# An expert layer's first pair: token rows fetched block by block, gate and up chunks in turn, seven refilled pieces loaded as halves

## The chip, the cores and the metric

The kernel runs on one core of one Trainium2 chip. The metric is the device time of one execution in microseconds; the time before is the median of three runs.

## The reference, cut to what matters

Two layers. Each layer projects x, mixes four groups (two attentions, two convolutions), multiplies by W_out and normalises; then comes an expert-choice mixture of experts, which is where the change lies:

```python
logits = (x @ w_router).astype(jnp.float32) + b_router
aff = jax.nn.softmax(logits, axis=-1)
gates, idx = lax.top_k(aff.transpose(0, 2, 1), cap)          # cap = 64 tokens for each of 16 experts
xs = x[idx]                                                  # rows of the chosen tokens
hid = silu(xs @ w_gate) * (xs @ w_up)                        # 1024 -> 1024, per expert
o = (hid @ w_down) * gates
y = zeros.at[idx].add(o)
x = layer_norm(ALPHA * x + y)
```

x is 512 x 1024, every expert matrix is 1024 x 1024, and all is float32. The expert weights are 16 x 3 x 4 MB = 201 MB (192 MiB) a layer.

## The kernel before, in words

**Work.** The experts are worked in 8 pairs; the 64 tokens of each of two experts fill the 128 partitions. The weights of a pair come as 24 chunks of 1 MB (`PAIR_CHUNKS`): 8 of gate (G), 8 of up (U), 8 of down (O). Two chunks that follow one another are a piece of 2 MB (`JOINED = 2`), so a layer has 96 pieces, number 0 to 95, and pair p starts with piece 12p. A chunk of G or U is one block k of 128 input features: 4 matmuls (two experts by two halves of the output, 64 columns of weights each, 512 columns streamed) at L914. Float32 matmuls appear in the trace as two records each, so a chunk has 8 records. The O chunks are at L937, the scatter of the results at L881.

**The ring.** 20 slots of 1 MB hold 10 pieces (`TURN`, `TURNS = 10`). The queue of SyncE (SP) loads the pieces in order. Pieces 0 to 9 are loaded ahead, before the expert stage starts. Piece n >= 10 takes the place of piece n - 10: SP waits on the semaphore `freed` for the second chunk of that piece, then issues one 2 MB transfer (L463). For the pieces in `SPLIT` it waits for the first chunk, issues 1 MB (L465), waits for the second and issues 1 MB (L468). SP works its list strictly in order. A chunk counts as freed when the first matmul of what TensorE does behind it has ended (`then_inc(freed, ...)` at the first matmul of the next chunk, or at the first matmul of a fetch that stands between).

**The first pair.** For pairs 1 to 7 GpSimd gathers the token rows from DRAM and TensorE transposes them. For pair 0 the gather would come too late, so TensorE fetches the rows itself: `fetched(n)` (L842) multiplies X by a one-hot matrix (128 x 128 matmuls at L852, four token tiles accumulated) and gets xs transposed, for two blocks k at a time, into bank 6 or 7; ScalarE copies them to `xsT` (L1842). Two calls stand ahead of chunk 0, one ahead of chunk 4 and one ahead of chunk 8. The chunks come in the order of `FIRST_PAIR`: G0 G1 U0 U1 G2 G3 U2 U3 and so on; `lay_out` puts the weights of pair 0 into DRAM in that order. After the last row block ScalarE scales X by ALPHA (L1847), then applies silu to G (L1850). VectorE multiplies by U (L1512), TensorE transposes (L489) and goes on to O.

In the text "F" is a block of fetch matmuls, and "chunk c" counts within a pair.

Of the kernel before, what the change touches and what calls it, by code (L numbers as in the profile page):

```python
# [32 lines left out]
ACT = mybir.ActivationFunctionType  # L33
AX_X = mybir.AxisListType.X

P = 128
DEPTH, D, S = 2, 1024, 512
KD = D // P
NT = S // P
# [29 lines left out]
PIECES = PAIRS * PAIR_CHUNKS // JOINED  # L69
LAST = PAIRS - 1  # L70
TURN = (6, 14, 2, 0, 4, 10, 12, 16, 18, 8)
TURNS = len(TURN)
LN2_SLOT = 18


SPLIT = (TURNS, TURNS + 1, TURNS + 2, TURNS + 4, PIECES - 1)
FIRST_PAIR = [(kind, k) for g in range(KD // 2) for kind in "GU" for k in (2 * g, 2 * g + 1)]


def ring_loads():  # L80
# [72 lines left out]
PLACE = (0, 2, 1, 3)  # L153
# [7 lines left out]
def bank_uses():  # L161


    order = []
    for place, t in enumerate(TILE_ORDER):
        for half in range(2):
            order.append((("xT", t, half), (4 + 2 * place + half) % 8))
    order += [(("in", i), i % 4) for i in range(SC_C)]
    order += [(("conv", 0), 6), (("conv", 1), 7)]
    order += [(("ssq", 0), 4), (("ropeD", 0), 5), (("ssq", 1), 4), (("ropeD", 1), 5), (("ropeD", 2), 4), (("gvT",), 5),  # L170
              (("ropeK",), 4), (("mean",), 5), (("var",), 6), (("in", SC_C), 7)]
    order += [(("qup", 0), 0), (("qup", 1), 1), (("qup", 2), 0), (("kup", 0), 1), (("ropeQ",), 0), (("kup", 1), 1),
              (("vup", 0), 0), (("vup", 1), 1)]
    order += [(("in", i), (i + 1) % 2) for i in range(SC_C + 1, N_IN)]
    order += [(("SD", i), 2 + i % 3) for i in range(NT * GQ_H)]
    order += [(("TD", i), 5 + i % 2) for i in range(NT * GQ_H)]
    order += [(("YD", n), 7) for n in range(NT)]
    order += [(("SA", i), i % 4) for i in range(NT * MLA_H)]
    order += [(("TA", i), 5 + i % 2) for i in range(NT * MLA_H)]
    order += [(("YA", 0), 7), (("YA", 1), 4)]  # L180
    for n in range(2):
        order += [(("mix", t, n), t) for t in range(NT)]
        order += [(("x1T", t, n), 4 + t % 2) for t in range(NT)]
    order += [(("logits",), 6), (("wsum",), 7), (("late",), 7), (("affT",), 7), (("edges",), 6), (("rank",), 7)]
    for p in range(PAIRS):
        order += [(("rows", n), 6 + n % 2) for n in range(4)] if p == 0 else [(("xsT", p, half), 6 + half) for half in range(2)]
        order += [(("G", p, n), n) for n in range(2)] + [(("U", p, n), 2 + n) for n in range(2)]
        order += [(("table", q), 5 - q % 2) for q in tables_in(p)]
        order += [(("hT", p, half), 6 + half) for half in range(2)]
        order += [(("O", p, n), 4 + n) for n in range(2)]  # L190
        if p < LAST:
            order += [(("Y", p, n, t), 6 + t % 2) for n in range(2) for t in range(NT)]
    order += [(("O", LAST, 2), 4)]
    for n, own in enumerate(((0, 1, 2, 3), (6, 7, 0, 1), (2, 3, 6, 7))):
        order += [(("Y", LAST, n, t), own[t]) for t in range(NT)]
    place, count = {}, [0] * 8
    for name, bank in order:
        place[name] = (bank, count[bank])
        count[bank] += 1
    return place, count  # L200
# [5 lines left out]
def trunk(nc, x_in, positions, tokens, w_in, w_uq, w_ukv, w_router, params, w_out, ln1, ln2, w_moe,  # L206
# [3 lines left out]
    with ExitStack() as ctx:  # L210
# [24 lines left out]
        X = sb("X", [P, NT, D])  # L235
# [71 lines left out]
        xsT = view(work, 9216, KD, P)  # L307
# [3 lines left out]
        G = cst[:, ONES:ONES + S]  # L311
        ln2_gb = slots(LN2_SLOT, 1)

        onehot = [cos_a[:], sin_a[:]]
# [32 lines left out]
        freed = sem("freed")  # L347
# [44 lines left out]
        def full(eng, name, lay):  # L392

            bank, n = bank_count(name, lay, 1)
            eng.wait_ge(bank_full[bank], n)

        def read_out(eng, name, lay):

            bank, n = bank_count(name, lay, 2)
            eng.wait_ge(bank_free[bank], n)  # L400
# [6 lines left out]
        def B(name):  # L407
            return banks[USES[name][0]]
# [4 lines left out]
        def freesem(name):  # L413
            return bank_free[USES[name][0]]
# [67 lines left out]
        def _(pe):  # L482
            mm = nc.tensor.matmul
# [13 lines left out]
            for lay in range(DEPTH):  # L497
# [216 lines left out]
                n = NT - 1  # L714
# [61 lines left out]
                for n in range(2):  # L776
                    for t in range(NT):
                        name = ("mix", t, n)
# [63 lines left out]
                unread(1)  # L842


                def fetched(n, retire=0):

                    name = ("rows", n)
                    before(pe, name, lay)
                    for c in range(2):
                        k = 2 * n + c  # L850
                        for t in range(NT):
                            ins = mm(B(name)[:, c * P:(c + 1) * P], X[:, t, k * P:(k + 1) * P],  # L852
                                     onehot[0][:, PLACE[t] * P:(PLACE[t] + 1) * P], start=(t == 0), stop=(t == NT - 1))
                            if c == 0 and t == 0 and retire:
                                ins.then_inc(freed, retire)
                    ins.then_inc(fullsem(name), 1)

                pe.wait_ge(x1_ready, at(lay, 2 * NT, 2 * NT))
# [25 lines left out]
                for pair in range(PAIRS):  # L884
# [16 lines left out]

                    for c, (kind, k) in enumerate(FIRST_PAIR if pair == 0 else [(kind, k) for kind in "GU" for k in range(KD)]):
                        if k == 0:
                            for n in range(2):
                                before(pe, (kind, pair, n), lay)
                        fetching = pair == 0 and c in (4, 8)
                        if fetching:
                            fetched(c // 4 + 1, retire=1)
                        if (pair, kind) == (0, "G") and k % 2 == 0:
                            read_out(pe, ("rows", k // 2), lay)  # L910
                        w = chunk(c).rearrange("p (e f) -> p e f", e=2)
                        for n in range(2):
                            for e in range(2):
                                ins = mm(B((kind, pair, n))[64 * e:64 * e + 64, :], xsT[:, k, 64 * e:64 * e + 64],  # L914
                                         w[:, e, n * 512:(n + 1) * 512], start=(k == 0), stop=(k == KD - 1))
                                if n == 0 and e == 0 and c > 0 and not fetching:
                                    ins.then_inc(freed, 1)
                            if k == KD - 1:
                                ins.then_inc(fullsem((kind, pair, n)), 1)
# [10 lines left out]
                    for n in range(1 if pair == LAST else 2):  # L930
                        before(pe, ("O", pair, n), lay)
                        for q in range(KD // 2):
                            w = chunk(2 * KD + n * (KD // 2) + q).rearrange("p (k e f) -> p k e f", k=2, e=2)
                            for i in range(2):
                                k = 2 * q + i
# [633 lines left out]
        def _(ac):  # L1569
# [15 lines left out]
            for lay in range(DEPTH):  # L1585
# [244 lines left out]
                for pair in range(PAIRS):  # L1830
# [6 lines left out]
                    if pair > 0:  # L1837
                        quarter_copies("xsT", xsT)
                    else:
                        for n in range(4):  # L1840
                            full(ac, ("rows", n), lay)
                            act(xsT[:, 2 * n:2 * n + 2, :].rearrange("p c f -> p (c f)"), B(("rows", n))[:, 0:2 * P],  # L1842
                                ACT.Copy).then_inc(freesem(("rows", n)), 1)
                    if pair == 0:
                        ac.wait_ge(x1_stored, at(lay, 16 * NT, 16 * NT))
                        for t in range(NT):
# [180 lines left out]
```

## Time and profile before

| | us |
|---|---|
| median of 3 runs | 1472.83 (1471.87 to 1474.85) |
| the profiled execution, its own time | 1471.98 |
| its span in the trace | 1470.2 |
| TensorE busy (matmul) | 1365.1 (93%) |
| VectorE / ScalarE / GpSimd busy | 496.2 / 293.1 / 105.8 |
| SP's queue, share of the 16 DMA engines | 70.8% |
| mean granted TensorE clock | 0.988 of full speed |

Times in the trace are counted from the span's start. The expert stage of layer 1 runs from 273.8 to about 728 us, that of layer 2 from 998.8 to about 1450; the two are alike, so that layer 2 reads as layer 1 plus 725 us. The page gives the share of each DMA engine and the rate in 40 slices of the span; the windows view gives the same for any stretch, the timeline gives single instructions, and the chain of waits says which work ended last at each step.

### The profile page before, as it was taken

To read this page: it belongs to the slowest core of one execution; us is meant where nothing else is said; L and a number is where in the kernel's file an instruction comes from. 1 tells how busy PE (TensorE), PEld (TensorE's weight loads), DVE (VectorE), ACT (ScalarE), POOL (GpSimd) and SP (SyncE) were. 2 spreads that over 40 slices of the span, in tenths; PEclk is the share of its full clock that TensorE was granted. 3 is DMA by queue.
4 is the path that set the end of the run, shared out by engine and by line. 5 is a ranking of instruction groups with operands and counts; after the bars stand their busy time and mean duration, and the time that the engine had idled before them with its cause. 6 is when DMAs were issued, how large, how long until landed. Compare 5 with 4: busy or idle time off the path is not lost.

```text
span 1470.2 us, 15583 instructions
## 1 busy us (share of the span) xinstructions
PE 1365.1 (93%) x6372; PEld 711.5 (48%) x6372; DVE 496.2 (34%) x1001; ACT 293.1 (20%) x517; POOL 105.8 (7%) x86
## 2 busy tenths in 40 slices
PE   6999999899999999989889998999999999999894
PEld 5766578444334334333467575774343343343332
DVE  6775745311111111110549467261201201201205
ACT  4236630010001001000043457111100000000000
POOL 2320000000000000000133200000000000000001
PEclk9999999999999999999999999999999999999997
DMA  9100353999999999999950012469999999999993
GB/s 377 70 1 1 144 202 150 381 429 416 427 427 429 427 427 427 426 428 427 421 232 0 0 58 100 193 255 388 429 414 428 428 428 427 427 425 429 427 427 163
DMA packets 44405, 459.94 MB, mean 313 GB/s; under 512 B 7856, under 2 KB 8624, under 8 KB 14640
## 3 DMA queue, kind: packets, MB, share of 16 engines
q1 hardware_dynamic: 34416, 436.88, 70.8%
q10 hardware_dynamic: 6752, 10.54, 2.0%
q0 software_dynamic: 3168, 11.54, 1.9%
q8 instruction: 51, 0.84, 0.2%
q14 instruction: 18, 0.15, 0.0%
HBM read 450.55 MB, written 8.39 MB: 312 GB/s over the span
## 4 chain that ended last, share of the span: by engine, by line
PE 75%; DMA 12%; DVE 5%; issue 3%; ACT 3%; ACTq 1%; SPq 0%; DVEq 0%; POOLq 0%
PE bank L914 24%; PE bank L937 13%; PE bank L534 11%; DMA ring<-w_moe 10%; PE bank L881 8%; PE bank L791 2%; PE bank L795 2%; PE bank L794 2%; DMA wr<-w_router 2%; PE bank L489 2%; PE bank L852 1%; PE bank L679 1%; PE bank L959 1%; PE bank L869 1%; PE bank L567 1%
## 5 line engine op out<-in xcount | busy, mean ns | idle before, releaser
L914 PE MATMUL bank<-ring,work 128*64 128x512 f32 x1632 | 357.3, 594 | 13.0 <-issue 8.8
L914 PEld LDWEIGHTS bank<-ring,work 128*64 128x64 f32 x1632 | 134.0, 137 | 222.0 <-issue 201.1
L937 PE MATMUL bank<-ring,w_up 128*64 128x512 f32 x800 | 180.4, 600 | 14.5 <-ACT w_up L1834 9.3
L1512 DVE TENSOR_TENSOR work<-work,bank 128x512 f32<-128x512 f32 x32 | 22.0, 688 | 473.1 <-PE bank L914 472.3
L1531 DVE TENSOR_TENSOR X<-X,bank 128x512 f32<-128x512 f32 x112 | 77.1, 688 | 251.4 <-PE bank L881 251.4
L881 PE MATMUL bank<-work,cst 128*128 128x512 f32 x240 | 116.3, 618 | 9.7 <-ACT work L1855 9.7
L937 PEld LDWEIGHTS bank<-ring,w_up 128*64 128x64 f32 x800 | 63.0, 138 | 121.7 <-issue 106.2
L914 PE MATMUL bank<-work 128*64 128x512 f32 x416 | 92.4, 593 | 1.5 <-issue 1.5
L534 PE MATMUL bank<-x_hi,w_hi 128*128 128x512 f32 x288 | 79.2, 420 | 7.8 <-ACT w_hi L1602 4.1
L881 PEld LDWEIGHTS bank<-work,cst 128*128 128x128 f32 x240 | 38.6, 189 | 87.3 <-DVE X L1531 36.7
L1151 DVE SCALAR_TENSOR_TENSOR bank<-X,par,bank 128x512 f32<-128x512 f32 x120 | 79.9, 748 | 0.9 <-DVE ring L1125 0.9
L1855 ACT ACTIVATE work<-bank 128x512 f32<-128x512 f32 x30 | 17.9, 597 | 266.9 <-PE bank L937 266.9
L534 PE MATMUL bank<-x_lo,w_hi 128*128 128x512 f32 x288 | 70.9, 390 | 0.0
L534 PEld LDWEIGHTS bank<-x_hi,w_hi 128*128 128x128 f32 x288 | 55.2, 196 | 27.1 <-issue 11.9
L914 PEld LDWEIGHTS bank<-work 128*64 128x64 f32 x416 | 35.1, 137 | 54.7 <-issue 52.2
L1834 ACT ACTIVATE w_up<-bank 128x512 f32<-128x512 f32 x32 | 17.6, 595 | 219.0 <-PE bank L489 219.0
L1909 POOL COPY cur<-slot_i 128x1 int32<-128x1 int32 x14 | 7.8, 554 | 742.5 <-PE bank L489 634.2
L534 PEld LDWEIGHTS bank<-x_lo,w_hi 128*128 128x128 f32 x288 | 54.1, 188 | 11.4
L1850 ACT ACTIVATE work<-bank 128x512 f32<-128x512 f32 x32 | 19.1, 597 | 200.3 <-PE bank L914 200.3
L1602 ACT ACTIVATE w_hi<-ring 128x2048 fp32r<-128x2048 f32 x18 | 34.6, 1920 | 64.6 <-PE bank L534 63.2
L489 PE MATMUL bank<-cst,work 128*128 128x128 f32 x248 | 36.8, 280 | 2.5 <-DVE work L1512 0.4
L937 PE MATMUL bank<-work,w_up 128*64 128x512 f32 x160 | 36.1, 595 | 3.1 <-ACT w_up L1834 3.1
(225 smaller groups left out, 1513.7 us busy)
## 6 DMA issues: line engine op xcount, KB each, us to landing
ring<-w_moe SPq DMA_DIRECT2D x146, 2048.0 KB, 25.5
work<-w_moe SPq DMA_DIRECT2D x36, 2048.0 KB, 21.2
ring<-w_moe SPq DMA_DIRECT2D x20, 1024.0 KB, 8.4
ring<-w_in SPq DMA_DIRECT2D x18, 1024.0 KB, 15.7
ring<-w_out SPq DMA_DIRECT2D x8, 1024.0 KB, 29.7
work<-ln SPq DMA_DIRECT2D x4, 1024.0 KB, 16.8
x_rows<-X ACTq DMA_DIRECT2D x8, 512.0 KB, 6.1
out<-X POOLq DMA_DIRECT2D x8, 512.0 KB, 6.5
```

The source lines that it names most:

```text
L489: ins = nc.tensor.transpose(B(name)[:, c * P:(c + 1) * P], src[:, c * P:(c + 1) * P], ident)
L534: ins = mm(B(("in", i))[:, :], (hi, lo)[w][:, k, fc * P:(fc + 1) * P], (x_hi, x_lo)[x][:, k, :], start=(first and k == 0), stop=(last and ...
L791: ins = mm(B(name)[:, :], mix_hi[:, k, rows], hi, start=(number == 0), stop=False)
L794: mm(B(name)[:, :], mix_hi[:, k, rows], lo, start=False, stop=False)
L795: ins = mm(B(name)[:, :], mix_lo[:, k, rows], hi, start=False, stop=(number == 7))
L881: mm(B(name)[:, :], G[:, t * P:(t + 1) * P], o_sb[:, n * 512:(n + 1) * 512], start=True, stop=True).then_inc(fullsem(name), 1)
L914: ins = mm(B((kind, pair, n))[64 * e:64 * e + 64, :], xsT[:, k, 64 * e:64 * e + 64], w[:, e, n * 512:(n + 1) * 512], start=(k == 0), stop= ...
L937: ins = mm(B(("O", pair, n))[64 * e:64 * e + 64, :], hidT[:, k, 64 * e:64 * e + 64], w[:, i, e], start=(k == 0), stop=(k == KD - 1))
L1151: did(nc.vector.scalar_tensor_tensor(out=B(("conv", j))[:, :], in0=u[:, j, tap:tap + S], scalar=par[:, c:c + 1], in1=B(("conv", j))[:, :], ...
L1512: nc.vector.tensor_tensor(hid[:, cols], hid[:, cols], B(("U", pair, n))[:, :], ALU.mult)\
L1531: nc.vector.tensor_tensor(X[:, t, cols], X[:, t, cols], B(name)[:, :], ALU.add)\
L1602: act(w_hi[:, n % 2], ring[:, n], ACT.Copy).then_inc(w_hi_ready, 1)
```

## The change

The rows are fetched one block k at a time, each into a bank of its own turn (eight uses of banks 6 and 7 instead of four). Two single fetches stand ahead of chunk 0, and the other six ahead of chunks 2, 4, 6, 8, 10 and 12. The chunks of pair 0 alternate G0 U0 G1 U1 and so on, and the weights in DRAM with them. ScalarE copies eight blocks of 128 columns instead of four of 256. `SPLIT` now holds pieces 10 to 16 and 95, instead of 10, 11, 12, 14 and 95.

```diff
-SPLIT = (TURNS, TURNS + 1, TURNS + 2, TURNS + 4, PIECES - 1)
-FIRST_PAIR = [(kind, k) for g in range(KD // 2) for kind in "GU" for k in (2 * g, 2 * g + 1)]
+SPLIT = (*range(TURNS, TURNS + 7), PIECES - 1)
+FIRST_PAIR = [(kind, k) for k in range(KD) for kind in "GU"]
...
-        order += [(("rows", n), 6 + n % 2) for n in range(4)] if p == 0 else [(("xsT", p, half), 6 + half) for half in range(2)]
+        order += [(("rows", k), 6 + k % 2) for k in range(KD)] if p == 0 else [(("xsT", p, half), 6 + half) for half in range(2)]
...
-                def fetched(n, retire=0):
-
-                    name = ("rows", n)
+                def fetched(k, retire=0):
+
+                    name = ("rows", k)
                     before(pe, name, lay)
-                    for c in range(2):
-                        k = 2 * n + c
-                        for t in range(NT):
-                            ins = mm(B(name)[:, c * P:(c + 1) * P], X[:, t, k * P:(k + 1) * P],
-                                     onehot[0][:, PLACE[t] * P:(PLACE[t] + 1) * P], start=(t == 0), stop=(t == NT - 1))
-                            if c == 0 and t == 0 and retire:
-                                ins.then_inc(freed, retire)
+                    for t in range(NT):
+                        ins = mm(B(name)[:, 0:P], X[:, t, k * P:(k + 1) * P],
+                                 onehot[0][:, PLACE[t] * P:(PLACE[t] + 1) * P], start=(t == 0), stop=(t == NT - 1))
+                        if t == 0 and retire:
+                            ins.then_inc(freed, retire)
                     ins.then_inc(fullsem(name), 1)
...
-                        fetching = pair == 0 and c in (4, 8)
+                        fetching = (pair, kind) == (0, "G") and 1 <= k < KD - 1
                         if fetching:
-                            fetched(c // 4 + 1, retire=1)
-                        if (pair, kind) == (0, "G") and k % 2 == 0:
-                            read_out(pe, ("rows", k // 2), lay)
+                            fetched(k + 1, retire=1)
+                        if (pair, kind) == (0, "G"):
+                            read_out(pe, ("rows", k), lay)
...
-                        for n in range(4):
-                            full(ac, ("rows", n), lay)
-                            act(xsT[:, 2 * n:2 * n + 2, :].rearrange("p c f -> p (c f)"), B(("rows", n))[:, 0:2 * P],
-                                ACT.Copy).then_inc(freesem(("rows", n)), 1)
+                        for k in range(KD):
+                            full(ac, ("rows", k), lay)
+                            act(xsT[:, k, :], B(("rows", k))[:, 0:P], ACT.Copy).then_inc(freesem(("rows", k)), 1)
```

TensorE's order around pair 0, before (L852 is a fetch matmul, L914 a G or U matmul, L869 the table of the first experts' slots):

```order
L773 MATMUL bank<-cos_d,cst 128x512
L852 MATMUL bank<-cos_a,X 128x128 x16
L914 MATMUL bank<-ring,work 64x512 x16
L852 MATMUL bank<-cos_a,X 128x128 x8
L914 MATMUL bank<-ring,work 64x512 x16
L852 MATMUL bank<-cos_a,X 128x128 x8
L914 MATMUL bank<-ring,work 64x512 x24
L914 MATMUL bank<-work 64x512 x8
L869 MATMUL bank<-w_up,cos_a 128x17 x4
```

The same place after the change (L850 is the fetch, L912 G or U, L867 the table; the left out rows alternate in the same way):

```order
L773 MATMUL bank<-cos_d,cst 128x512
L850 MATMUL bank<-cos_a,X 128x128 x8
L912 MATMUL bank<-ring,work 64x512 x8
L850 MATMUL bank<-cos_a,X 128x128 x4
L912 MATMUL bank<-ring,work 64x512 x8
...
L850 MATMUL bank<-cos_a,X 128x128 x4
L912 MATMUL bank<-ring,work 64x512 x8
L912 MATMUL bank<-work 64x512 x8
L867 MATMUL bank<-w_up,cos_a 128x17 x4
```

The same 32 fetch matmuls and 64 G and U matmuls stand there. Before there are three blocks of fetches, each followed by a block of G and U; now there are seven of each.

SP's queue at pieces 11 to 18 (L463 is a whole piece, L465 and L468 its halves), the difference in layer 1:

```order
 L465 DMA ring<-w_moe 128x2048
 L468 DMA ring<-w_moe 128x2048
-L463 DMA ring<-w_moe 128x4096
 L465 DMA ring<-w_moe 128x2048
 L468 DMA ring<-w_moe 128x2048
-L463 DMA ring<-w_moe 128x4096 x2
+L465 DMA ring<-w_moe 128x2048
+L468 DMA ring<-w_moe 128x2048
```

Pieces 13, 15 and 16 turn from one transfer each into two; from piece 17 on the queue is as before.

## Rows read from the trace of the kernel before

**Rows 1.** The page, 40 slices of 36.8 us: DMA share and rate.
```profile
DMA  9100353999999999999950012469999999999993
GB/s 377 70 1 1 144 202 150 381 429 416 427 427 429 427 427 427 426 428 427 421 232 0 0 58 100 193 255 388 429 414 428 428 428 427 427 425 429 427 427 163
```
**Rows 2.** The chain of waits in order of time: start, length, what.
```profile
447.90 27.69 PE bank L914 x128
...
502.96 27.69 PE bank L914 x128
...
617.61 36.30 DMA ring<-w_moe
...
676.37 36.60 DMA ring<-w_moe
713.11 3.67 PE bank L959 x32
```
**Rows 3.** Windows view: stretch, busy time of each engine, clock, DMA share, GB/s.
```profile
279.50:281.00 1.50, 1.50 (x8) 0.43 (x6) 0.00 (x0) 0.00 (x0) 0.00 (x0) 1.00 0.07 30
281.00:283.00 2.00, 2.00 (x12) 0.72 (x10) 0.00 (x0) 0.00 (x0) 0.00 (x0) 1.00 0.84 217
...
342.00:344.00 2.00, 2.00 (x12) 0.86 (x10) 0.00 (x0) 0.00 (x0) 0.00 (x0) 1.00 1.00 303
344.00:346.00 2.00, 2.00 (x12) 0.74 (x10) 0.00 (x0) 0.00 (x0) 0.00 (x0) 1.00 0.79 303
...
400.00:600.00 200.00, 192.12 (x859) 77.80 (x856) 28.75 (x56) 16.89 (x29) 6.25 (x8) 1.00 1.01 427
...
1067.00:1070.00 3.00, 3.00 (x16) 1.21 (x14) 0.00 (x0) 0.00 (x0) 0.00 (x0) 1.00 0.90 273
```
**Rows 4.** Timeline of SP's queue: start, length, engine, line, operation, tiles, count.
```profile
280.36 0.33 SPq L465 DMA_DIRECT2D ring<-w_moe  x1
...
317.59 0.33 SPq L463 DMA_DIRECT2D work<-w_moe  x1
...
328.46 3.01 SPq L463 DMA_DIRECT2D ring<-w_moe  x2
...
342.27 0.33 SPq L463 DMA_DIRECT2D ring<-w_moe  x1
...
1067.31 0.33 SPq L463 DMA_DIRECT2D ring<-w_moe  x1
```
**Rows 5.** Timeline of TensorE's matmuls in pair 0: start, length of the block.
```profile
273.80 3.81 PE L852 MATMUL bank<-cos_a,X 128*128 128x128 f32 x32 [0.75 <-issue]
277.54 7.09 PE L914 MATMUL bank<-ring,work 128*64 128x512 f32 x32
284.56 2.05 PE L852 MATMUL bank<-cos_a,X 128*128 128x128 f32 x16
286.54 7.09 PE L914 MATMUL bank<-ring,work 128*64 128x512 f32 x32
293.56 2.05 PE L852 MATMUL bank<-cos_a,X 128*128 128x128 f32 x16
```
**Rows 6.** Timeline of the weight loads in a G and U block (layer 1).
```profile
287.02 0.14 PEld L914 LDWEIGHTS bank<-ring,work 128*64 128x64 f32 x2 [0.29 <-issue]
...
292.60 0.14 PEld L914 LDWEIGHTS bank<-ring,work 128*64 128x64 f32 x2 [0.28 <-issue]
```
**Rows 7.** Timeline of the fetch matmuls, two short stretches of one block.
```profile
285.78 0.72 PE L852 MATMUL bank<-cos_a,X 128*128 128x128 f32 x5
...
286.33 0.28 PE L852 MATMUL bank<-cos_a,X 128*128 128x128 f32 x1
```
**Rows 8.** Timeline of ScalarE in pair 0.
```profile
275.86 0.38 ACT L1842 ACTIVATE work<-bank 128x256 f32<-128x256 f32 x1 [14.57 <-PE bank L852]
...
295.93 3.88 ACT L1847 ACTIVATE X<-X 128x1024 f32<-128x1024 f32 x4
```

## The prediction, made before the changed kernel ran

> **What bounds the kernel now.** I read first the 40 slices [rows 1]: from the ninth slice to the twentieth, and again in layer 2, the DMA engines are full and the rate stands at 427 GB/s, the rate that the window from 400 to 600 us also shows [rows 3]. The expert stage is thus a stream of weights at a fixed rate. Then the chain of waits [rows 2]: a pair of experts takes TensorE 502.96 - 447.90 = 55.1 us, while its 24 chunks of 1.049 MB take 24 x 1.049 / 427 = 58.9 us of transfer. TensorE lives on the ten pieces loaded ahead for the first pairs and then runs into the stream: from 617.61 on the chain is two DMA transfers of 36.3 and 36.6 us, and the end of the layer hangs on the landing at 713.11. So an expert stage ends a fixed stretch of transfer after **the last moment at which the DMA engines had nothing to do**. The question is where that moment is.
>
> There are two candidates. The first is the start of the refill: piece 10 is issued at 280.36 [rows 4], when the loads made ahead have run out; the windows show 30 GB/s from 279.5 to 281 and 217 to 283 [rows 3]. The second is easy to miss: 303 GB/s in both windows from 342 to 346 [rows 3], against 427 around them, which is (1 - 303/427) x 4 = 1.16 us of transfer lost. SP's timeline says why [rows 4]: two issues from 328.46 to 331.47 (pieces 20 and 21), then none until 342.27 (piece 22). Piece 22 takes the slots of chunks 0 and 1 of pair 1, so it waits for TensorE to finish the scatter of pair 0, turn pair 1's rows and work two chunks. Over the down phase of pair 0 TensorE frees slots more slowly than the stream fills them, and the queue runs dry. Layer 2 has the same hole: 273 GB/s from 1067 to 1070, with the issue at 1067.31 [rows 3, 4]. Behind it every pair adds 58.9 - 55.1 = 3.8 us of backlog, so it is the last one.
>
> Hence in each layer the end follows **the issue of piece 22**, which is paced by TensorE, and not the issue of piece 10.
>
> **The change part by part.**
>
> *Earlier first refill.* Ahead of chunk 0 stand now 8 fetch matmuls instead of 16. Chunk 0 started 277.54 - 273.80 = 3.74 us after the first fetch; a block of half that length took 286.54 - 284.56 = 1.98 [rows 5]. So piece 10's first half goes out 1.76 us earlier, near 278.6, while the ahead loads still run, and the hole at 280 nearly closes. Worth at most 1.76 us a layer. I count it at nothing: it makes the stream arrive earlier at the second hole, where it waits for piece 22 anyway. The time gained turns into idle time before 343.
>
> *Splits of pieces 13, 15 and 16.* Their first halves go out one or two chunks earlier, all before the second hole: nothing, for the same reason. It costs SP three more issues of 0.33 us a layer [rows 4] between waits of several microseconds: nothing.
>
> *More alternations on TensorE.* The number of matmuls is the same, but a fetch block and a G/U block alternate seven times instead of three. From the start of one F block to that of the next it is 293.56 - 284.56 = 9.00 us [rows 5]. In it are 16 pairs of G/U records at (292.60 - 287.02) / 13 = 0.43 us a pair [rows 6], 6.87 us, and 16 fetch records at (286.33 - 285.78) / 5 = 0.11 us [rows 7], 1.77 us. What is left, 0.36 us, is the price of going from one kind to the other and back. Four more of these are **+1.44 us** a layer. The bounds: nothing, if the switches were hidden; and 0.36 with as much again for each, if a block of half the length hid less of its waits, 2.9 us. I take the row itself, since it is for exactly this pair of kinds. TensorE is busy without a gap there, so the whole of it moves pair 0's end, pair 1's start and the issue of piece 22, to about 343.7. What the Trainium skill says of this stands in "TensorEngine Tiling (Array Packing)", Key Properties: changing the tiling mode drains the engine, and fetches use the full array where G and U use 64 columns. "TensorE: Matmul & The Clock Gate", Single matmul latency, gives a constant of 166 ns at full clock; as an estimate from that page, two drains an alternation would be 0.33 us and the four 1.33 us, which would make the sum over both layers 0.2 us smaller.
>
> *ScalarE.* Eight copies of at most 0.38 us [rows 8] instead of four. A block is now wanted by TensorE only after the next fetch and, from the second on, two more chunks. The tightest is the first: its fetch ends near 273.80 + 0.9 = 274.7, the copy by 275.2, and the second fetch keeps TensorE until about 275.8: hidden, with half a microsecond to spare. If that cover were gone, the excess would add to the 1.44. The scaling of X, 3.88 us [rows 8], comes only after the last copy, now near 304.2 (275.8 plus six rounds of 9.00/2 + 0.18 = 4.68, plus a copy), and ends near 308.1. silu of G waits behind it; G's last chunk is now chunk 14, whose first half ends near 308.3. Hidden too, by little, and silu has until U's first half at 310.1 before VectorE would wait for it.
>
> *The restart at piece 22.* Before, its first packets came while piece 21 was ending. Now piece 21 ends earlier (the stream is ahead) and piece 22 comes later, so the restart is a cold one. How much more that loses no row shows directly. Below: nothing, the stream is just shifted by 1.44 us. Above: the first refill, which was cold, lost until 283, from its issue, (281 - 280.36) + (1 - 217/427) x 2 = 1.62 us [rows 3, 4], against 1.16 at piece 22, so 0.46 more. I take 0.1, near the lower end, since the row at 342 shows a restart that was already nearly dry.
>
> Sum: (1.44 + 0.1) x 2 layers = **+3.1 us**. Against the profiled execution, 1471.98, that is 1475.1; the median of the runs shown lies 0.85 above that execution, so the forecast for the median is 1472.83 + 3.1 = **1475.9 us**. About 0.2% (2.9 us) is what a measurement of this kernel can tell from no change, so my value stands on that border.
>
> **The rivals.**
>
> *The earlier start is kept (faster).* If the dip at 342 is not a dry queue but a passing slowness of the engines, the stream is unbroken from piece 10 on, its end follows the first issue, and TensorE's 1.44 us hide in its waits on the ring near the layer's end. Then it is -1.76 x 2 = -3.5 us: 1469.3. It decides from the point at which piece 22 is issued before piece 21's packets end. For it: the DMA share is still 1.00 from 342 to 344 [rows 3]. Against it: the dip stands exactly at the first issue after eleven microseconds of none, in both layers, and the share falls to 0.79 behind it. The Trainium skill has this rival as a rule ("DMA: Bandwidth & Descriptors", Rules for kernel authors): issue a DMA early and wait for it late. Chance 0.07.
>
> *The alternations cost less than half of what I read (no change).* The 0.36 could sit mostly in the bank and ScalarE waits at the ends of the old, longer blocks, which the single blocks meet earlier. Then piece 22 moves by 0 to 0.7 us and the time is 1472.8 to 1474.2. Against it: TensorE shows no idle time there. Chance 0.15.
>
> *A further stall (clearly slower).* The scaling of X delays silu, and with it hT and the whole down phase, or the restart takes its full 0.46: another 0.5 to 1.5 us a layer, 1476.9 to 1479. Chance 0.13.
>
> **How the numbers follow.** My case has 0.65, with an own range of +2.2 to +4.0 us. A little over half of it lies beyond 2.9 us. Slower by over 0.2%: 0.36 + 0.13 = 0.49. Within 0.2%: 0.29 + 0.15 = 0.44. Faster: 0.07. The range leaves out the faster rival and the far end of the slow one: 1472.4 to 1478.2.
>
> **What the changed profile would show.** Right: the first refill issued near 278.6 and the rate without its hole at 280; chunk 0 starting 1.8 us earlier, but the table matmuls behind the last U chunk 1.4 us later; then no issue between about 332.9 and 343.7, with a deeper dip there, the DMA engines idle for one or two microseconds; the landing behind 676 about 1.5 us later than 713.1; layer 2 starting 1.5 us later and the same again in it. Also a dip near piece 18 (issued near 317.59 + 1.44 = 319.0 [rows 4]), where the stream, now ahead, catches up with TensorE. Wrong: an issue of piece 22 at or before 342.3 would refute the price of the alternations; an end that moves earlier though piece 22 is issued later would refute the claim that this issue sets the end; and a layer 1 that keeps its length while the times differ elsewhere would put the cause outside pair 0.

## The result, and the profile after

The median is 1477.20 us (14 runs, 1475.17 to 1480.20) against 1473.48 us for the kernel before in the same comparison (14 runs). The ratio is 1.0030, 95% interval 1.0022 to 1.0038: slower by 3.2 to 5.6 us. The forecast was +3.1 us and 1475.9, in a range of 1472.4 to 1478.2. It was built on the median of three runs, 1472.83; fourteen runs of the same kernel give 1473.48, so 0.65 us of the distance to 1477.20 comes from the base.

| | before | after |
|---|---|---|
| profiled execution, its span | 1470.2 | 1475.1 |
| TensorE busy | 1365.1 | 1370.1 |
| first fetch of layer 1 / layer 2 | 273.80 / 998.84 | 274.40 / 1002.00 |
| first fetch to the first refill's issue | 6.56 / 6.56 | 4.77 / 4.78 |
| first fetch to the table matmuls | 35.62 / 35.62 | 37.00 / 37.01 |
| first fetch to the issue of piece 22 | 68.47 / 68.47 | 69.85 / 69.86 |
| first fetch to the landing that ends the waits | 439.17 / 438.94 | 440.41 / 440.64 |

These marks are used for all kernels below, layer 1 / layer 2, in us. The first fetch and the table are starts in TensorE's timeline, the issues are from SP's timeline, and the landing is the end (start plus length) of the last DMA entry of a layer in the chain of waits. The expectations of the first eight experiments count the landing to TensorE's entry behind it, which is 0.14 us later (439.3 for 439.17). A layer is called undisturbed here if TensorE's clock was granted in full through its fetches and its first pair's down phase; stretches at half are shown further down.

TensorE's timeline after, first pair of layer 1 (it answers to [rows 5]):

```profile
274.40 2.02 PE L850 MATMUL bank<-cos_a,X 128*128 128x128 f32 x16 [0.75 <-issue]
276.35 3.65 PE L912 MATMUL bank<-ring,work 128*64 128x512 f32 x16
279.93 1.16 PE L850 MATMUL bank<-cos_a,X 128*128 128x128 f32 x8
281.02 3.65 PE L912 MATMUL bank<-ring,work 128*64 128x512 f32 x16
284.61 1.16 PE L850 MATMUL bank<-cos_a,X 128*128 128x128 f32 x8
...
311.40 1.07 PE L867 MATMUL bank<-w_up,cos_a 128*128 128x17 f32 x8
```

Chunk 0 starts 1.95 us behind the first fetch instead of 3.74. One round of a single fetch and two chunks takes 284.61 - 279.93 = 4.68 us, as the prediction worked out, and the table comes 37.00 us behind the first fetch, 1.38 late.

SP's timeline after, the first refill and pieces 20 to 22 (for [rows 4]):

```profile
279.17 0.33 SPq L465 DMA_DIRECT2D ring<-w_moe  x1
...
330.44 3.01 SPq L463 DMA_DIRECT2D ring<-w_moe  x2
...
344.25 0.33 SPq L463 DMA_DIRECT2D ring<-w_moe  x1
```

The windows view after (for [rows 3]; the last two columns are the DMA share and GB/s):

```profile
279.50:281.00 1.50, 1.50 (x12) 0.97 (x8) 0.00 (x0) 0.00 (x0) 0.00 (x0) 1.00 0.89 194
281.00:283.00 2.00, 2.00 (x11) 0.77 (x12) 0.00 (x0) 0.28 (x1) 0.00 (x0) 1.00 0.89 328
...
342.00:344.00 2.00, 2.00 (x12) 0.78 (x10) 0.00 (x0) 0.00 (x0) 0.00 (x0) 1.00 0.23 90
344.00:346.00 2.00, 2.00 (x12) 0.86 (x10) 0.00 (x0) 0.00 (x0) 0.00 (x0) 1.00 0.63 115
346.00:348.00 2.00, 2.00 (x12) 0.77 (x10) 0.00 (x0) 0.00 (x0) 0.00 (x0) 1.00 0.77 303
...
400.00:600.00 200.00, 192.12 (x864) 77.94 (x862) 28.74 (x56) 16.88 (x29) 6.26 (x8) 1.00 1.01 427
```

The hole at 280 is half filled: 194 and 328 GB/s instead of 30 and 217. The hole at 343 is now three times as deep: (1 - 90/427) x 2 + (1 - 115/427) x 2 + (1 - 303/427) x 2 = 3.6 us of transfer lost, against 1.16. What was won at the start stands idle before piece 22. In the same unit, from 0 to 20 us behind the first fetch 2.5 / 2.4 us are lost instead of 3.6 / 3.4, and from 50 to 90 us 3.5 / 3.1 instead of 0.9 / 0.9: the hole grew by about the 1.0 to 1.1 us gained at the start and the 1.4 us by which the issue came later. From there on the stream is full, and the chain of waits (for [rows 2]) ends the layer with it:

```profile
619.58 36.08 DMA ring<-w_moe
...
678.12 36.69 DMA ring<-w_moe
...
714.95 3.67 PE bank L957 x32
```

The landing is 1.24 us later behind the first fetch in layer 1 and 1.70 in layer 2. That is 2.9 us of the 4.9 by which the two profiled spans differ. The other 2.0 us lie ahead of the first fetches (0.60 in layer 1, 1.32 from layer 1's landing to layer 2's first fetch), in code that the change leaves alone. The granted clock accounts for about 1.1 of them, in layer 2. Windows view of before, then of after, the same stretch (PEclk is the third column from the right):

```profile
745.00:753.00 8.00, 7.43 (x26) 6.05 (x27) 6.11 (x8) 3.54 (x3) 0.00 (x0) 0.79 1.02 417
```
```profile
745.00:753.00 8.00, 5.34 (x13) 4.22 (x14) 6.88 (x9) 5.63 (x7) 0.00 (x0) 0.58 1.03 424
```

At the start of layer 2, where TensorE has just been waiting, the clock is for a while at half (1.2 GHz), in one execution 3.4 us long and in the other 6.8. All the profiles have such stretches at this place and near 260 us, of either length, with and without the change. From the first matmul of layer 2's projection (745.57 before, 747.65 after) to its first fetch it takes 253.3 to 253.4 us in the four profiles with the short stretch and 254.1 to 254.7 in the ten with the long one: here 253.27 and 254.35. So the single execution's difference there is not the change's. The 0.60 us ahead of layer 1 are not explained by the length of the stretch near 260; they lie inside the spread of that first fetch over the fourteen profiles, 273.58 to 274.40.

### The profile page after: what moved, and what is told of

The parts are those of the page before. It is cut to its first block, busy times and chain, and to the rows that moved or that the text cites. A ratio compares the mean times of both kernels' runs of the same rounds, so it can differ in the third digit from the quotient of the medians.

```text
span 1475.1 us, 15605 instructions
## 1 busy us (share of the span) xinstructions
PE 1370.1 (93%) x6372; PEld 713.1 (48%) x6372; DVE 495.9 (34%) x1001; ACT 294.7 (20%) x525; POOL 106.0 (7%) x86
## 4 chain that ended last, share of the span: by engine, by line
PE 75%; DMA 12%; DVE 5%; issue 3%; ACT 3%; ACTq 1%; SPq 0%; DVEq 0%; POOLq 0%
PE bank L912 24%; PE bank L935 13%; PE bank L534 11%; DMA ring<-w_moe 10%; PE bank L879 8%; PE bank L791 2%; PE bank L795 2%; PE bank L794 2%; DMA wr<-w_router 2%; PE bank L489 2%; PE bank L850 1%; PE bank L679 1%; PE bank L957 1%; PE bank L867 1%; PE bank L764 1%
## 5 line engine op out<-in xcount | busy, mean ns | idle before, releaser
L912 PE MATMUL bank<-ring,work 128*64 128x512 f32 x1632 | 359.0, 594 | 13.1 <-issue 8.8
L912 PEld LDWEIGHTS bank<-ring,work 128*64 128x64 f32 x1632 | 133.2, 137 | 218.6 <-issue 196.6
L912 PE MATMUL bank<-work 128*64 128x512 f32 x416 | 92.4, 592 | 1.5 <-issue 1.5
L912 PEld LDWEIGHTS bank<-work 128*64 128x64 f32 x416 | 35.1, 137 | 54.7 <-issue 52.0
L489 PE MATMUL bank<-cst,work 128*128 128x128 f32 x248 | 36.8, 280 | 2.5 <-DVE work L1510 0.3
```

Of the source, the lines that this page charges most:

```text
L489: ins = nc.tensor.transpose(B(name)[:, c * P:(c + 1) * P], src[:, c * P:(c + 1) * P], ident)
```

## The experiments

There were twelve runs, four of them repetitions. Ratios are to the kernel before, run beside them on the same chip. A loss is in us of transfer at 427 GB/s, as above.

**The splits alone.** On the kernel before:

```diff
-SPLIT = (TURNS, TURNS + 1, TURNS + 2, TURNS + 4, PIECES - 1)
+SPLIT = (*range(TURNS, TURNS + 7), PIECES - 1)
```

> The kernel before with the seven split pieces alone. Theory 1 (the end of a layer follows the issue of piece 22, which TensorE paces): pieces 13, 15 and 16 lie ahead of the second hole, so nothing moves: from the first fetch to the landing that ends the waits it stays near 439.2 us in both layers (439.3 and 439.1 before, 440.6 and 440.8 after the change), and the time within 0.5 us of before. Theory 2 (the smaller transfers cost the stream something): the landing comes 0.5 us or more later in each layer, the time 1 us or more slower.

Measured: 1472.74 us, ratio 1.0000 (0.9991 to 1.0009); landing 438.96 / 439.21, piece 22 at 68.47 / 68.48. Theory 1 as written. The added splits do nothing here, with piece 22 whole.

**The change without them.** The changed kernel with the old list:

```diff
-SPLIT = (*range(TURNS, TURNS + 7), PIECES - 1)
+SPLIT = (TURNS, TURNS + 1, TURNS + 2, TURNS + 4, PIECES - 1)
```

> The changed kernel with the old list of split pieces, so that the fetches and the order alone are changed. Theory 1: all of the slowdown stays, 440.6 to 440.8 us from the first fetch to the landing, the time 3 to 4.5 us above before. Theory 2 (the splits carry part of it): the landing is 0.5 us or more nearer to that of before.

Measured: 1476.67 us, ratio 1.0023 (1.0013 to 1.0033); table at 37.00 / 37.01, piece 22 at 69.86 / 69.86, landing 440.45 / 440.67: in every mark the changed kernel. The slowdown is in the fetches and the order.

**A later first refill.** On the kernel before:

```diff
-SPLIT = (TURNS, TURNS + 1, TURNS + 2, TURNS + 4, PIECES - 1)
+SPLIT = (TURNS + 2, TURNS + 4, PIECES - 1)
```

> The kernel before, but pieces 10 and 11 are not split: the first refill is 2 MB and is issued only when chunk 1 is free, near 282.1 instead of 280.4. Theory 1: the start of the refill is worth nothing in either direction as long as the stream reaches piece 21's end before piece 22 is issued plus its latency; the start comes 1.7 us later and the hole at piece 22 shrinks from 1.16 us to nothing, so at most 0.6 us a layer are lost: time +0 to +1.2 us, landing 439.2 to 439.8 after the first fetch. Rival (the stream is unbroken from the first refill): 1.7 us later in each layer, +3.4 us.

Measured: 1474.24 us, ratio 1.0005 (0.9996 to 1.0014). The first refill goes out 8.28 us behind the first fetch, 1.72 later. Layer 2 lands at 439.26, against 438.94 before. The windows view of layer 2 of this kernel, at the start of the refill and at piece 22 (its first fetch is at 1002.09):

```profile
1009.00:1011.00 2.00, 2.00 (x12) 0.61 (x10) 0.00 (x0) 0.00 (x0) 0.00 (x0) 1.00 0.01 2
...
1070.00:1072.00 2.00, 2.00 (x12) 0.81 (x10) 0.00 (x0) 0.00 (x0) 0.00 (x0) 1.00 0.98 418
1072.00:1074.00 2.00, 2.00 (x12) 0.86 (x10) 0.00 (x0) 0.00 (x0) 0.00 (x0) 1.00 1.00 393
```

The first hole is wider and the second is nearly gone: in layer 2 the first 20 us lose 4.6 us instead of 3.4, and the stretch from 50 to 90 us loses 0.2 instead of 0.9. The landing is 0.3 us later, which lies inside the spread of the landing among layers of the kernel before (438.94 to 439.48). The rival's +3.4 us is excluded by the interval.

Layer 1 of this profile holds an experiment that nobody ordered. Its down phase met the half clock; windows view:

```profile
309.00:313.00 4.00, 3.23 (x26) 2.65 (x25) 2.89 (x12) 1.08 (x2) 0.69 (x1) 1.00 1.05 449
313.00:317.00 4.00, 3.98 (x12) 1.40 (x14) 0.35 (x1) 0.00 (x0) 1.23 (x1) 0.57 0.97 414
```

TensorE fell behind, piece 22 went out at 70.16 instead of 68.47 (+1.69), and the landing came at 441.36, 2.1 us behind layer 2's. The delay of TensorE ahead of piece 22 went whole into the layer's end.

**Piece 22 in halves.** On the kernel before:

```diff
-SPLIT = (TURNS, TURNS + 1, TURNS + 2, TURNS + 4, PIECES - 1)
+SPLIT = (TURNS, TURNS + 1, TURNS + 2, TURNS + 4, 22, PIECES - 1)
```

> The kernel before, with piece 22 split: its first half is issued when chunk 0 of pair 1 is free, one chunk (1.72 us) earlier, near 340.5. Theory 1: this closes the hole of 1.16 us in each layer: landing near 438.1 us after the first fetch, 303 GB/s from 342 to 346 becomes 427, and the time falls by 2 to 2.5 us. Rival (that hole does not set the end): no change.

Measured: 1471.49 us, ratio 0.9985 (0.9976 to 0.9994). SP's timeline and the windows view of this kernel, layer 1:

```profile
340.80 0.33 SPq L465 DMA_DIRECT2D ring<-w_moe  x1
342.51 0.33 SPq L468 DMA_DIRECT2D ring<-w_moe  x1
```
```profile
342.00:344.00 2.00, 2.00 (x12) 0.75 (x10) 0.00 (x0) 0.00 (x0) 0.00 (x0) 1.00 0.96 385
344.00:346.00 2.00, 2.00 (x12) 0.86 (x10) 0.00 (x0) 0.00 (x0) 0.00 (x0) 1.00 1.00 410
```

The first half leaves 1.71 us earlier behind the first fetch (66.76), the hole is all but closed (385 and 410 instead of 303 and 303; the loss from 50 to 90 us is 0.1 instead of 0.9), and the landing in layer 1 is 438.01, 1.16 us earlier. The undisturbed layers of the kernel before land at 439.1 on average; against that it is 1.1 us, and 0.8 in the repetition below. The hole had cost 0.9 to 1.2, so the size fits, within the spread. In layer 2 of this profile the fetches themselves met the half clock (the first block took 4.67 us to chunk 0 instead of 3.74), and the landing was 439.23.

**The same split on the changed kernel.**

```diff
-SPLIT = (*range(TURNS, TURNS + 7), PIECES - 1)
+SPLIT = (*range(TURNS, TURNS + 7), 22, PIECES - 1)
```

> The changed kernel, with piece 22 split as well, so that its first half is issued one chunk (1.72 us) earlier, near 342.5. Theory 1: the end still follows that issue, since the hole was wider there: 1.5 to 1.7 us a layer less than the changed kernel, 438.9 to 439.2 us from the first fetch to the landing, the time 3.0 to 3.4 us below the changed kernel and within 1.5 us of before. Rival (the slowdown comes from the alternations by another way than piece 22): it stays 3 us or more above before.

Measured: 1479.27 us (5 runs), ratio 1.0040 (1.0026 to 1.0054). This went against my expectation. Both layers of the profile met the half clock at the head of the down phase. TensorE's timeline of this kernel, layers 1 and 2:

```profile
314.25 5.10 PE L935 MATMUL bank<-work,w_up 128*64 128x512 f32 x16 [0.79 <-ACT w_up L1832]
1044.18 5.35 PE L935 MATMUL bank<-work,w_up 128*64 128x512 f32 x16 [0.79 <-ACT w_up L1832]
```

These 16 records take 3.65 us at the full clock. The half was issued at 69.58 / 69.84 instead of 68.13, and the landing came at 442.78 / 441.22. The half clock is only part of the answer: the first half still left no later than the whole piece had in the changed kernel (69.85), and the landing is 2.4 / 0.6 us later than there. The repetition and the last section go on from here.

**Three fetch blocks.** The changed kernel, blocks k grouped as below, three more than one to a bank, the rest of the order and all splits as in the change:

```diff
+ROWS = ((0,), (1,), (2, 3, 4), (5, 6, 7))
...
-                        fetching = (pair, kind) == (0, "G") and 1 <= k < KD - 1
+                        fetching = (pair, kind) == (0, "G") and k in (1, 4)
                         if fetching:
-                            fetched(k + 1, retire=1)
+                            fetched(2 if k == 1 else 3, retire=1)
```

> Gate and up chunks in turn and the early first refill as in the change, but the fetches in three blocks: blocks 0 and 1 ahead of chunk 0, then 2 to 4 ahead of chunk 2 and 5 to 7 ahead of chunk 8. Theory 1: without the four added alternations TensorE's time in the first pair is that of before (first fetch to table matmuls 35.6 us, against 37.0 in the change), piece 22 is issued as before, and landing and time are those of before, within 0.6 us, though the refill starts 1.8 us earlier. Rival (single blocks or the order G U cost by themselves): the slowdown of the change stays, in whole or part. Second rival (the early start is worth something): 1 to 3.5 us faster.

Measured: 1472.91 us, ratio 1.0000 (0.9991 to 1.0009). TensorE's timeline of this kernel:

```profile
274.04 2.02 PE L852 MATMUL bank<-cos_a,X 128*128 128x128 f32 x16 [0.75 <-issue]
276.00 3.65 PE L914 MATMUL bank<-ring,work 128*64 128x512 f32 x16
279.58 2.94 PE L852 MATMUL bank<-cos_a,X 128*128 128x128 f32 x24
282.45 10.52 PE L914 MATMUL bank<-ring,work 128*64 128x512 f32 x48
292.90 2.94 PE L852 MATMUL bank<-cos_a,X 128*128 128x128 f32 x24
...
309.66 1.06 PE L869 MATMUL bank<-w_up,cos_a 128*128 128x17 f32 x8
```

The table is at 35.62, to the hundredth that of before; piece 22 at 68.47, landing 439.09 / 439.38. Gate and up in turn, two single blocks at the start, the early refill at 4.77 and all the splits are still in, and the slowdown is gone: it was the four added alternations. The second rival fails too, but it is not tested by itself: the first 20 us lose 3.5 / 3.9 us of transfer here, as before the change, so the earlier first issue did not make an earlier stream.

**Three blocks and piece 22 in halves.** The same with 22 added to the list of splits.

> As the kernel with three fetch blocks, with piece 22 split too. Theory 1: now the two causes act together: piece 22's first half goes out near 340.5, the stream is ahead, and the hole is narrower than any before: landing 437.5 to 438.1 us after the first fetch, the time 2.5 to 3.5 us below before, the fastest so far. Rival: not faster than the kernel before with piece 22 split.

Measured: 1471.68 us, ratio 0.9991 (0.9982 to 1.0000); landing 438.78 / 439.07, which misses the 437.5 to 438.1 that I expected. The second hole is closed (393 and 414 GB/s in the two windows), but the early start gives nothing. Windows view of this kernel, layer 1:

```profile
280.00:282.00 2.00, 2.00 (x21) 2.00 (x19) 0.00 (x0) 0.00 (x0) 0.00 (x0) 1.00 0.83 268
282.00:284.00 2.00, 2.00 (x13) 0.74 (x13) 0.00 (x0) 0.49 (x1) 0.00 (x0) 1.00 0.95 303
...
286.00:288.00 2.00, 2.00 (x12) 0.72 (x10) 0.00 (x0) 0.00 (x0) 0.00 (x0) 1.00 0.94 324
288.00:290.00 2.00, 2.00 (x12) 0.61 (x10) 0.00 (x0) 0.00 (x0) 0.00 (x0) 1.00 1.10 283
```

The three-deep fetch block stands right behind the first two chunks and leaves SP nothing to issue: over the first 20 us behind the first fetch 3.8 / 3.1 us of transfer are lost (20 us less the mean rate over 427), hardly less than before (3.6 / 3.4). An earlier first issue is not an earlier stream if the next issues don't keep up. This tells why the landing is not earlier than in the kernel before with piece 22 in halves (438.01); of the 0.8 to 1.1 us by which it is later, the transfer lost accounts for 0.3 at most. The rest is in the last section.

**Late refill and piece 22 in halves.**

```diff
-SPLIT = (TURNS, TURNS + 1, TURNS + 2, TURNS + 4, PIECES - 1)
+SPLIT = (TURNS + 2, TURNS + 4, 22, PIECES - 1)
```

> Pieces 10 and 11 whole (first refill 1.7 us later) and piece 22 split. Theory 1: with the second hole closed, the start of the refill decides: landing about 1.2 to 1.7 us later than in the kernel before with piece 22 split alone, so near 439.5, the time near that of before or up to 1 us slower. Rival (the start never matters): as fast as with piece 22 split alone, 2 us or more below before.

Measured: 1472.57 us, ratio 1.0000 (0.9991 to 1.0009); landing 439.43 / 439.05. The undisturbed layers with the early refill and the same split land at 438.01 (above) and 438.30 (its repetition, below). With the second hole closed, the same late refill that had cost nearly nothing costs 0.8 to 1.4 us a layer. This turns the argument round and it holds: the layer's end follows the last hole, whichever that is. The time agrees: 1.0000 here against 0.9985 and 0.9983 with the early refill.

**The changed kernel once more.** No edit.

> The changed kernel once more. Of its 3.7 us the trace shows 1.2 and 1.7 us between first fetch and landing; the rest stands ahead of the first fetches, where the half clock came at other places. Theory A (that rest is chance): first fetch to landing is again 440.4 to 440.7 us in both layers, and the rest differs from the first profile. Theory B (the change makes the half clock fall in the first pair's down phase more often, as in both layers of the changed kernel with piece 22 split): one layer or both show down matmuls at the half clock some 40 us behind the first fetch, piece 22 issued 1.5 us later than 69.9 us behind it, and a landing near 442.

Measured: 1477.63 us, ratio 1.0026 (1.0016 to 1.0036). Layer 1: piece 22 at 69.85, landing 440.40, as in the first profile (theory A). Layer 2 met the half clock (theory B). TensorE's timeline there:

```profile
1042.20 5.35 PE L935 MATMUL bank<-work,w_up 128*64 128x512 f32 x16 [0.78 <-ACT w_up L1832]
```

Those 16 records take 3.65 us at the full clock. Piece 22 at 71.55 (+1.70), landing 442.09 (+1.69).

**The kernel before once more.** No edit.

> The kernel before once more, for its spread: both theories expect piece 22 at 68.5 us behind the first fetch and the landing at 438.9 to 439.3; a half clock in the first pair's down phase here would speak against theory B.

Measured: 1473.52 us in its one run; piece 22 at 68.47 / 68.47, landing 439.48 / 438.95, no half clock in the first pair.

**The changed kernel with piece 22 in halves, once more.** No further edit.

> The changed kernel with piece 22 split, once more. Theory A (the half clock in both down phases was chance): piece 22's first half is issued 68.1 us behind the first fetch, the landing comes at 439.0 to 439.6. Theory B (it belongs to this order of work): the half clock is there again, piece 22 at 69.6 to 69.9, landing 441 or later.

Measured: 1476.88 us in its one run. No half clock in the first pair this time, and the half goes out at 68.13 / 68.14, as worked out. But the landing is 440.69 / 441.85, not 439.0 to 439.6: **both expectations fail**, theory A at the landing and theory B at the issue. Windows view of this kernel, layer 1:

```profile
342.00:344.00 2.00, 2.00 (x13) 0.72 (x10) 0.00 (x0) 0.00 (x0) 0.00 (x0) 1.00 0.62 152
344.00:346.00 2.00, 2.00 (x12) 0.86 (x10) 0.00 (x0) 0.00 (x0) 0.00 (x0) 1.00 0.97 377
346.00:348.00 2.00, 2.00 (x12) 0.83 (x10) 0.00 (x0) 0.00 (x0) 0.00 (x0) 1.00 1.01 356
```

From 50 to 90 us behind the first fetch this kernel loses 2.5 / 2.6 us of transfer where the changed kernel loses 3.5 / 3.1. So some 0.8 us a layer are saved in the sum over all DMA engines, and yet the last piece does not land earlier. Here the issue of piece 22 alone does not set the end; see the last section.

**Piece 22 in halves on the kernel before, once more.**

> The kernel before with piece 22 split, once more, since its gain is small. If closing the hole at piece 22 is worth what the first run showed: 1.5 to 2.5 us below before, the landing 438.0 to 438.4 us behind the first fetch in a layer without the half clock in its first pair (439.0 to 439.5 before), and no stretch below 380 GB/s from 342 to 346. If the first run was chance: within 0.7 us of before.

Measured: 1470.45 us, ratio 0.9983 (0.9973 to 0.9993). Layer 2: the first half of piece 22 at 66.76, landing 438.30, and 397 GB/s from 1069 to 1071 us, right behind its issue at 1068.50, as expected. Layer 1 met the half clock at the head of its down phase (5.13 us for the 16 records), the first half at 68.23, landing 439.74. The two comparisons give a gain of 2.2 and 2.5 us, and both intervals leave out 1: this version beats the kernel before and the changed one.

## Why the prediction came out as it did

**The bound.** Right for the kernel before and the changed one. In each layer the end follows the issue of piece 22. It is shown from four sides: TensorE slower ahead of it by the alternations (+1.38, landing +1.24 / +1.70), TensorE slower by the clock (+1.69 and +1.70, landing +2.1 and +1.69), the issue made earlier (-1.71, landing 1.1 and 0.8 us earlier, about the hole's width), and the start of the refill made later with the hole open (+0.3) and closed (+0.8 to +1.4). One kernel goes against it: in the changed kernel with piece 22 in halves the half left 1.72 us earlier and the landing did not come earlier (440.69 / 441.85). What the prediction left out is told in the last section: a piece has landed only with the last of its 16 landing updates, and these can drift apart.

**The earlier first refill, counted at nothing.** Right. It went out 1.79 us earlier behind the first fetch (1.76 worked out) and made the first 20 us lose 1.0 to 1.1 us less, and the landing still moved by what piece 22's issue moved: on average over the undisturbed layers, 439.1 before (six layers, two of them with the added splits) and 440.5 after (five layers, two of them with the old splits), 1.39 us against 1.38.

**The splits of pieces 13, 15 and 16, counted at nothing.** Right for this change: 1.0000 alone, and the slowdown stays without them. Whether they cost something together with piece 22 in halves is open (last section).

**The alternations, +1.44 us a layer.** Right in kind and size: 1.38. The 0.36 us for a round was measured as 0.345. (From the rows shown the sixteen fetch records come to 0.11 x 16 = 1.76 us, not 1.77, which would make it 0.37; that is rounding.) That it goes with the number of rounds, and not with single blocks as such or with the order of gate and up, is shown by the three-block kernel, whose first pair takes 35.62 us as before. A round of half the length cost the same (4.68 us against half of 9.00), so the second bound, 2.9 us, is out. What the 0.345 us are made of no run shows. The estimate from the Trainium skill's page "TensorE: Matmul & The Clock Gate" (Single matmul latency, there for one bf16 matmul), 1.33 us, lies 0.05 below the measured 1.38, the one from the row (1.44) 0.06 above it; the trace can't choose between them.

**ScalarE, hidden.** Right, by as little as stated. ScalarE's timeline after (for [rows 8]):

```profile
275.56 0.28 ACT L1840 ACTIVATE work<-bank 128x128 f32<-128x128 f32 x1 [13.68 <-PE bank L850]
...
304.67 3.88 ACT L1844 ACTIVATE X<-X 128x1024 f32<-128x1024 f32 x4
308.97 0.60 ACT L1847 ACTIVATE work<-bank 128x512 f32<-128x512 f32 x1 [0.42 <-PE bank L912]
```

The scaling of X ends at 308.55, and silu still waits 0.42 us for TensorE. The first copy ends at 275.84, half a microsecond before chunk 0 starts.

**The restart, +0.1.** Too small to be seen. The two landings give -0.14 and +0.32, within the spread of the landing among profiles of one kernel (438.94 to 439.48 before); the averages above, 1.39 against 1.38, leave nothing for it. The upper end of 0.46 is unlikely.

**The dip near piece 18.** Wrong: from 20 to 50 us behind the first fetch only 0.1 and 0.2 us are lost. The stream did not catch up with TensorE there; I had let it run 1.8 us ahead, but the refill's start still loses 2.4 to 2.5 us against 3.4 to 3.6, so it ran 1.0 to 1.1 ahead.

**The rivals.** The earlier start was not kept: piece 22's hole is a dry queue, since issuing that piece earlier closes it (303 to 385 and 410 GB/s). The alternations did not cost less than half: 1.38. The further stall is the rival to be careful with: it stood for 1476.9 to 1479, and 1477.20 lies in it, while my own case, +2.2 to +4.0, ends at 1476.8. In the difference of the medians, +3.7, my case holds; by the ratio, 4.4 us, the time lies just above it too. Of the two causes that the rival named, ScalarE's wait and the restart's full 0.46, neither is in the trace.

**The total.** +3.1 was forecast. The trace shows 2.9 us at the place where the forecast had put them (2.8 by the averages); the comparisons give 1.0030, 1.0026 and, without the splits, 1.0023, that is 3.4 to 4.4 us, with intervals from 1.0013 to 1.0038. 3.1 us is 1.0021. So the term may be a little short, and what may be missing is the half clock at the head of pair 0's down phase, which costs 1.4 to 1.7 us each time. It was met in 3 of the 10 layers profiled with seven fetch blocks and in 2 of the 18 with three. If these shares were real, it would add (0.30 - 0.11) x 2 x 1.6 = 0.6 us on average, an estimate. With so few layers they may be chance; that stays open.

The chance I gave the slower side, 0.49, was low for a mechanism that held in every run with piece 22 whole. What kept it there was the size, which lies on the border of what a measurement tells apart, not the sign.

## What to carry to other kernels

Where a full stream of transfers ends a stage, find the last moment at which its queue ran dry, by looking for windows below the stream's rate and at the issue behind them. What moves that issue moves the end, until the hole is closed and an earlier one becomes the last. Work moved ahead of such a hole to start the stream sooner is lost in it, and anything that it costs the engine that frees the buffers is paid in full. The cheap remedy is at the hole itself: on the kernel before, the one piece behind it, issued in halves, gained 2.2 to 2.5 us, where the added splits at the start gained nothing. It is no rule that this adds up with other splits: on the changed kernel the same remedy gained nothing in two runs.

## What the runs showed of the hardware that I had not expected

**The half clock is a lottery with a price.** The granted clock falls to half for stretches of 3.4 or 6.8 us where TensorE has just waited or worked on small matmuls: near 260 and 745 and between 984 and 995 us in every profile, near 655 in seven and near 1382 in five of the fourteen, at the head of pair 0's down phase in 5 layers of 28. At that last place, ahead of a hole that TensorE paces, such a stretch delays piece 22 by 1.4 to 1.7 us. It moves from one execution to the next, and the range of the runs (5.0 us after, 4.3 before) is larger than the effect.

**The saved transfer of the changed kernel with piece 22 in halves arrives on average, but not with the last of 16.** The trace has, for each piece, 16 landing updates, as many as there are DMA engines; the piece counts as landed with the last of them. For the piece that ends a layer, in undisturbed layers (us behind the first fetch, layer 1 / layer 2 where there are two):

| kernel | lost in the first 90 us | mean of the 16 updates | the last of them | first to last |
|---|---|---|---|---|
| before | 4.4 / 4.2 | 437.2 / 437.0 | 439.17 / 438.94 | 3.9 / 3.5 |
| before, 22 in halves (one layer of each profile) | 3.6, 3.2 | 436.3, 436.0 | 438.01, 438.30 | 3.6, 4.1 |
| late refill, 22 in halves | 4.7 / 4.9 | 437.5 / 437.3 | 439.43 / 439.05 | 3.9 / 3.4 |
| changed | 6.1 / 5.7 | 438.6 / 438.4 | 440.41 / 440.64 | 3.5 / 3.7 |
| changed, 22 in halves, once more | 5.0 / 5.0 | 437.8 / 437.7 | 440.69 / 441.85 | 5.0 / 6.2 |
| three blocks, 22 in halves | 3.9 / 3.6 | 436.6 / 436.4 | 438.78 / 439.07 | 4.3 / 4.6 |

The mean follows the holes everywhere: it is the loss of the first 90 us plus 432.3 to 432.8 us in 27 of the 28 layers (431.7 in the other), since behind them the stream is full. So the halves on the changed kernel did bring the mean 0.7 to 0.8 us forward. What took it away is the distance between the first update and the last: 4.1 to 6.2 us in the six layers that have both the seven pieces at the start and piece 22 in halves, 3.4 to 4.2 us in the 22 others. It is there early: 80 to 200 us behind the first fetch it is 3.4 / 4.5 us (median over the pieces) in the run above and 2.0 to 2.2 in both profiles of the changed kernel.

Why they drift apart is open; that each update stands for one engine is my reading. A hole that is closed does not do it (2.4 / 2.1 us with the late refill and piece 22 in halves), and a deep one does not prevent it (3.7 us in the first run of the changed kernel with piece 22 in halves, layer 1, which lost 4.1 us from 50 to 90 us). What the six layers share is the combination of the splits, and no run has it without the other parts of the change: the kernel before with both, or the changed kernel with the old list and piece 22 in halves, would tell whether the splits of pieces 13, 15 and 16 are the cause.
